# Which expert rows VectorE adds while the next block is routed

**Trace summary.** One profiled execution on the slowest core, in us unless ns is written; L12 is line 12 of the kernel. 1 busy time (PEld: TensorE's weight loads), 2 busy tenths in 40 slices (PEclk: granted clock), 3 DMA queues, 4 the chain that ended last, 5 costly groups with the idle time before them and its releaser, 6 DMA issues.

```text
span 3949.6 us, 33361 instructions
## 1 busy us (share of the span) xinstructions
PE 3215.5 (81%) x9308; PEld 1549.9 (39%) x9308; DVE 2873.3 (73%) x5788; ACT 1014.8 (26%) x2181; POOL 2519.5 (64%) x2355
## 2 busy tenths in 40 slices
PE   7776889985978887887889788978897886868877
PEld 4443334442424433443444244424442442323333
DVE  2257988765787687869786878687868687687775
ACT  2221121232123222422341144114421232111211
POOL 0014666655677777767776777676667566567774
PEclk9888999997999999999999999999999997979998
DMA  5257899989999999999999999999999999899996
GB/s 200 91 191 270 336 359 370 379 316 411 362 376 402 377 392 384 388 354 386 376 393 351 381 373 361 349 365 357 360 370 386 370 393 395 310 359 387 389 384 232
DMA packets 456950, 1380.74 MB, mean 350 GB/s; under 512 B 49216, under 2 KB 119744, under 8 KB 455744
## 3 DMA queue, kind: packets, MB, share of 16 engines
q0 software_dynamic: 331776, 1208.11, 78.9%
q1 hardware_dynamic: 98784, 147.78, 10.6%
q10 hardware_dynamic: 26208, 22.72, 1.7%
HBM read 1350.11 MB, written 28.31 MB: 349 GB/s over the span
## 4 chain that ended last, share of the span: by engine, by line
PE 36%; DMA 18%; POOL 16%; DVE 14%; issue 12%; ACT 3%; SPq 1%; ACTq 0%; DVEq 0%; POOLq 0%
PE sum_ps L957 12%; DMA u_ring<-expert_u_in,idx_tile 8%; POOL v_ring L769 8%; POOL u_ring L753 8%; DMA v_ring<-expert_v_in,idx_tile 7%; PE z_ps L900 6%; PE z_ps L852 4%; DVE u_ring L2040 3%; PE sum_ps L852 2%; PE z_ps L999 2%; DVE acc L2054 2%; PE pair_ps L1029 1%; DMA qd<-qk_turned 1%; PE pair_ps L1017 1%; DVE arena L2137 1%
## 5 line engine op out<-in xcount | busy, mean ns | idle before, releaser
L957 PE MATMUL sum_ps<-v_ring,diag 128*128 128x512 f32 x3100 | 1595.4, 648 | 454.2 <-DMA v_ring<-expert_v_in,idx_tile 407.6
L753 POOL DMA_INDIRECT u_ring<-expert_u_in,idx_tile x1152 | 1258.7, 1093 | 759.0 <-DVE dots L2040 445.3
L2040 DVE CUSTOM_DVE_ANT_0 u_ring<-u_ring,z_ps 128x1024 f32<-128x1024 f32 x1072 | 1297.8, 1217 | 427.0 <-DMA u_ring<-expert_u_in,idx_tile 356.0
L769 POOL DMA_INDIRECT v_ring<-expert_v_in,idx_tile x1152 | 1221.0, 1060 | 352.0 <-issue 328.0
L957 PEld LDWEIGHTS sum_ps<-v_ring,diag 128*128 128x128 f32 x3100 | 580.9, 203 | 1216.6 <-DMA v_ring<-expert_v_in,idx_tile 672.5
L2054 DVE SCALAR_TENSOR_TENSOR acc<-v_ring,coef,acc 128x1024 f32<-128x1024 f32 x368 | 472.5, 1284 | 8.9 <-DMA v_ring<-expert_v_in,idx_tile 8.8
L1532 ACT ACTIVATE diag<-ident,coef 128x128 f32<-128x128 f32 x775 | 289.7, 397 | 617.1 <-PE sum_ps L957 557.0
L852 PE MATMUL z_ps<-weights,arena 128*128 128x512 f32 x672 | 309.8, 612 | 18.6 <-ACT arena L1544 10.5
L900 PE MATMUL z_ps<-weights,arena 128*128 128x512 f32 x672 | 298.1, 597 | 1.1 <-ACT arena L1474 1.1
L2305 DVE TENSOR_REDUCE neg_max<-z_ps 128x1 f32<-128x128 f32 (+6 forms) x112 | 89.8, 803 | 179.3 <-PE z_ps L1001 179.0
L852 PEld LDWEIGHTS z_ps<-weights,arena 128*128 128x128 f32 x672 | 131.1, 198 | 181.4 <-issue 158.6
(11 more groups left out here) (249 smaller groups left out, 3081.2 us busy)
## 6 DMA issues: line engine op xcount, KB each, us to landing
u_ring<-expert_u_in,idx_tile POOLq DMA_INDIRECT x1152, 7.1
v_ring<-expert_v_in,idx_tile POOLq DMA_INDIRECT x1152, 7.1
weights<-w_in_in SPq DMA_DIRECT2D x6, 2048.0 KB, 18.4
u_ring<-w_query_in SPq DMA_DIRECT2D x16, 512.0 KB, 4.8
v_ring<-w_query_in SPq DMA_DIRECT2D x16, 512.0 KB, 7.9
weights<-w_out_in SPq DMA_DIRECT2D x2, 4096.0 KB, 24.1
weights<-w_query_in SPq DMA_DIRECT2D x1, 8192.0 KB, 54.0
qk_turned<-arena ACTq DMA_DIRECT2D x28, 256.0 KB, 9.3
```

The source lines that it names most:

```text
L753: pool.indirect_dma_start(u_rows[r % U_RING][:, :], None, ins["expert_u"], bass.IndirectOffsetOnAxis(ap=idx_tile[:, e % 2, at:at + 1], axis=0)
L769: pool.indirect_dma_start(v_rows[g % V_RING][:, :], None, ins["expert_v"], bass.IndirectOffsetOnAxis(ap=idx_tile[:, e % 2, at:at + 1], axis=0)
L957: mm = nc.tensor.matmul(sum_ps[:, half * W:(half + 1) * W], diag[:, by_tensor[g] % DIAGS, :], v_rows[g % V_RING][:, half * W:(half + 1) * ...
L2040: nc.vector.tensor_tensor_reduce(row, row, c, 1.0, 0.0, ALU.mult, ALU.add, dots[:, s % 2, r % TOP:r % TOP + 1]).then_inc(u_used, 1)
```

**Old kernel.**

- time, median of 3 runs: 3955.18 us (3949.32 to 3960.58)
- the profiled execution: its time, its span: 3951.32 us, 3949.6 us
- PE busy: 3215.5 us (81%)
- DVE busy: 2873.3 us (73%)
- POOL busy: 2519.5 us (64%)
- ACT busy: 1014.8 us (26%)
- queue of the gathers, share of 16 DMA engines: 78.9%
- v rows added by PE (L957): 1595.4 us
- v rows added by DVE (L2054), after the first of a block: 472.5 us, 368 rows, 1284 ns each
- u rows multiplied by DVE (L2040), with c in PSUM: 1297.8 us, 1072 rows, 1217 ns each

**Computes.**

```python
    u = expert_u[idx]
    act = jax.nn.gelu(jnp.einsum('td,thkd->thk', c, u).astype(jnp.float32), approximate=False)
    coef = (g * act).astype(c.dtype)
    return jnp.einsum('thk,thkd->td', coef, expert_v[idx])
```

**Change tried.** In steps 4 and 5 of a block (of eight), the rows of V that VectorE adds are others; TensorE adds the rest. The line is reached in blocks 1 to 6. It is 7 rows in place of 4 in step 4, and 4 other rows in step 5.

```diff
     if s < 4:
         return (2, 5, 8, 11, 14) if e > 4 else (2, 6, 10, 14)
-    return ((2, 6, 10, 14), (2, 6, 10, 13), (6, 13), ())[s - 4]
+    return ((4, 5, 6, 9, 12, 13, 14), (0, 1, 2, 3), (6, 13), ())[s - 4]
```

**Outcome.** Change in run time: -1.0%.

The kernel after takes 3913.56 us (median of 4 runs, 3904.32 to 3920.03), the kernel before, beside it, 3954.47 us: ratio 0.9898, 95% interval 0.9879 to 0.9917. It is 41 us faster.

What follows compares the result with a forecast made beforehand. The prediction took the nearly full DMA engines as the bound, leaving at most 35 us. It summed 2.4 and 0.6 us to 3 us a pass, 18 us over six passes, giving 3937 us, range 3915 to 3957.

Steps and rivals of the forecast that it cites:

- the first half of the mechanism: At L900's product: rows 4 and 5 leave TensorE's queue there, so the product ends 2.4 us earlier a pass.
- two places where rows of V delay the routing: Around the halves of L900, 2.4 us a pass to win, and among the query products, 0.6 us.
- The product of L900 ends earlier, 2.4 us a pass: On TensorE: rows 4 and 5 go, row 2 returns ahead where TensorE waits for data; 2.4 us off the end.
- Rows taken away expose waits for ScalarE's copies: On TensorE by L900: part of row 4 only filled the wait for a copy; a row costs 1.88 us.
- The 18 new adds cost VectorE nothing: 18 more rows at 1.28 us each fit VectorE's idle time; it is busy 18.19 of 30 us there.
- The feared delay by the four adds at the start of step 5: Adds could delay VectorE's dots and next u gathers by 2.5 us a pass, about 3970 us; slower had chance 0.10.
- Rows 13, 0 and 1 bring 0.6 us a pass: Among the query products: these rows leave TensorE, but DMA share 0.97 leaves little to win, 0.6 us a pass.
- The ceiling of 5.9 us a pass, 35 us in all: Most that can be had, from DMA shares 0.88 over 30 us and 0.97 over 77 us of one pass.
- the last 32 rows of a pass: Where the prediction said the change acts, in each of six passes, with the DMA engines all but full.
- The sum: Over six passes: 2.4 us and 0.6 us make 3 us a pass, 18 us in all.

**Why the prediction was wrong.**

Predicted were 3937 us with a range of 3915 to 3957; measured were 3913.56 against 3954.47 us. The direction and the first half of the mechanism held, the size did not: 18 us were forecast, 41 came. The prediction saw two places where rows of V delay the routing, the product with w_out and the query products, and took the second for worth next to nothing.

The main cause of the measured outcome: TensorE does its work in order, and rows of V stood in its queue ahead of results that VectorE waits for, from which in turn the gathers hang: the wait for VectorE's dots is the longest that GpSimd has ahead of its u gathers, 445.3 us before and 398.5 after. The change takes rows out of the stretch between the turned heads and the first scores, the first products with the keys (11 rows to 5, of which four fill a gap), and of that from there to the second scores (3 to 2). The first stretch fell from 51.5 to 44.3 us a block, in six blocks by 43 us; a higher granted clock in it (0.997 against 0.991) is some 0.3 us a block of that. That the places count and not the number is shown twice: 18 rows taken off TensorE at other places made the kernel 0.54% slower (ratio 1.0054, 1.0033 to 1.0076; a part of this was a lower clock after longer idle times of TensorE, 0.923 against 0.932), and three rows a block moved to new places in step 5 (its row 2 stays on VectorE), with the number unchanged, made it 0.76% faster (0.9924, 0.9903 to 0.9946). In the traces TensorE's instructions of these stretches stand one behind the other in the order of the program. The Trainium skill, "TensorE: Matmul & The Clock Gate", section "The mechanism", says that matmuls are strict FIFO in start and end; by that rule a row in the queue delays the product behind it, and the trace agrees: in block 4 before, a row starts at 2099.90 us and the product behind it at 2101.62.

Point by point:

- The product of L900 ends earlier, 2.4 us a pass. Held: from the turned heads to the start of the mix it was 18.9 us before and 16.4 after, 2.5 less. The wait of the mix fell from 37.4 to 16.7 us in six blocks and GpSimd's stall behind it from 33.3 to 13.8 us.
- Rows taken away expose waits for ScalarE's copies. Held: TensorE's idle time ahead of L900 rose from 1.1 to 14.3 us.
- The 18 new adds cost VectorE nothing. Held: 23.4 us more busy time of L2054 (472.5 to 495.9 us), in a kernel 39 us shorter. The feared delay by the four adds at the start of step 5 did not come: with that part of the change alone the kernel was 0.76% faster.
- Rows 13, 0 and 1 bring 0.6 us a pass, as the DMA share of 0.97 leaves little to win. This step failed. It was the mis-sized term: 7.0 us a pass (42.0 in six blocks) of VectorE's wait for the scores, ahead of the picking of the best keys, vanished, and steps 5 and 6 became 12.9 + 7.7 = 20.6 us shorter, 3.4 us a pass. The prediction named neither this wait nor its price, and wrote the place off because of the share.
- The ceiling of 5.9 us a pass, 35 us in all, read from 1 less the DMA share. It failed with the same step: 41 us were gained. The kernel before already had 1.02 at 401 GB/s over 30 us of the same block. In the window in which the ceiling left 2.3 us, the share went from 0.97 to 1.02 and the rate from 385 to 407 GB/s. Over rows 80 to 95 of blocks 1 to 6, weighted by time, the share was 0.94 before and 1.01 after, at 366 and 396 GB/s. The 77 us window of one block mixed the waits at its start with the fuller stretch after them. On the rate, the Trainium skill, "DMA: Bandwidth & Descriptors", section "Where 436 GB/s comes from", says that for transfers between HBM and SBUF a limit near 358 GB/s for a core binds, the 716 GB/s of a stack divided by its two cores. Here one core ran alone and moved 407 GB/s over 73 us, so that limit did not bind it.
- The place of the change. The prediction puts it in the last 32 rows of a pass; it acts in rows 64 to 95 of the 128. The sum did not use this.

It is not the first scores alone. With rows 0 and 1 of step 5 taken off TensorE but rows 2 and 3 left there the stretch to the first scores was 2.7 us shorter, and the kernel 0.12% slower or the same (1.0012, 0.9996 to 1.0028): the second wait for scores rose from 1.01 to 3.93 us, and once a block GpSimd waited 2.3 to 2.4 us for a free V buffer. How much each of these two took is not separated; no run has one without the other. With rows 2 and 3 alone on VectorE there was no gain either (1.0011, 0.9994 to 1.0027). Only all of rows 0 to 3 together gave it. The time from the turned heads to the second scores goes better with the outcome than that to the first: it was 64.8 us before, 63.8 and 63.9 us in these two runs without gain, 59.9 to 61.9 us in the three that gained in part (either half of the change alone, and the change with three rows a block fewer on VectorE), 56.0 us with the whole change and 69.2 us in the run that was slower; among the three it doesn't rank them. In the first of the two VectorE still added two rows while it picked; whether its relief from them has a share in the gain once the scores come early was not tried.

What stays open: the two halves of the change alone gave 0.69% and 0.76%, together 1.45%, the whole change 1.02%. The halves and the whole were not timed beside each other, and the intervals, of 0.2 to 0.3% each, nearly close the gap of 0.4%. Whether the rest is real was not tried. The waits add up: that for the scores fell by 15.6 and 26.4 us with the halves, by 41.9 us with both.

**What to carry to other kernels.**

Where an engine that works in order serves both a bulk stream and a chain that others wait for, it is first of all the place of the bulk work in its queue that costs; its amount counts where the gaps are full. List what stands between each start of the chain and each result that somebody waits for, put bulk rows only into gaps that the chain leaves (here 7.5 us, four rows), and move the rest to an engine with room. Do it for all results in a row; clearing the way to the first and crowding the way to the second gave nothing. And don't take a busy share of 0.97, averaged over a window that mixes waiting and flow, for a ceiling: look at the shares of its parts, and at the highest rate elsewhere in the same trace.

**What the runs showed of the hardware.**

The share of the DMA engines, as the profile counts it, can go over 1 in a window (1.02 at 407 GB/s over 73 us, gathers of 4 KB rows). 396 GB/s was held on average over rows 80 to 95 of six blocks, where the kernel before held 366.

TensorE's granted clock fell while it waited. In block 4 of the kernel before, behind 6.03 us of idle time, it was 0.50, the lower of its two levels (1.2 of 2.4 GHz), and a row took 3.78 us in place of 1.88. With 18 rows taken off TensorE at places where it waits anyway, the idle time there was 10.99 us, the mean clock in the 20 us ahead of the turned heads 0.65 in place of 0.81, and TensorE's busy time 3206 us where the same number of instructions had taken 3169.5 in the kernel after.
